# Moving a gated product on the vector engine ahead of the sums it used to follow

## The chip, the cores and the metric

The kernel runs on one core of a Trainium2 chip. The metric is the device time of one execution in microseconds (us), and the number reported is the median over several executions.

## The reference: what is computed

One inference step of a one-layer hybrid decoder. A prompt of 1040 rows and 64 sample rows (8 sequences of 8) go through an RWKV-7 branch and an indexer-selected sparse attention; the two are merged with gates, and a gated ConvFFN with d_ff = 2816 follows. Only the ConvFFN matters here:

```python
def conv_ffn(h, conv_prev, lp):
    u = h @ lp['w_up']
    a, b = u[..., :D_FF], u[..., D_FF:]
    ext = jnp.concatenate([conv_prev.astype(a.dtype), a], axis=1)
    c = lp['conv_b'] + ext[:, 0:T] * lp['conv_w'][0]
    for j in range(1, CONV_W):
        c = c + ext[:, j:j + T] * lp['conv_w'][j]
    y = (jax.nn.gelu(c, approximate=False) * b) @ lp['w_down']
```

Everything is float32.

## The kernel before

The code is written engine by engine, each with its own instruction stream and semaphores (`wait_ge` waits, `then_inc` signals). The last part of the program, `tail`, holds merge, ConvFFN and final norm. It goes through the 1104 rows in three groups of 368 columns. The first two groups run plain matmuls. The third, from 2455 us on, multiplies each 2x2 arrangement of half matrices with seven products of 184 columns instead of eight, in a list of 34 blocks, `BLOCKS3`: an `("up", f)` block makes feature tile f of both halves of the up projection (22 of them), a `("down", c, p)` block adds a chunk of feature tiles into two output tiles (12 of them). The order is up 0 to 8, down chunk 0 (4 blocks), up 9 to 16, down chunk 1, up 17 to 21, down chunk 2. Block numbers n below count from 0: block n is up n for n from 0 to 8, blocks 9 to 12 are down, 13 to 20 up, 21 to 24 down, 25 to 29 up, 30 to 33 down.

**TensorE, `block3(n)`.** In order, with four matmuls (k = 0 to 3) each, three in the last down chunk: A1 (into bank A), B1 (bank B), D1, A2, B2, E, D2. Bank B is used twice in a block. B2 may start when VectorE has read B1 out of it:

```python
pe.wait_ge(sum_made[2], n + 1)
pe.wait_ge(b_taken, 2 * n + 1)
product(BANK_B, ws[:, 2], mix(2), False).then_inc(b_made, 1)
```

**VectorE.** The loop over n that the diff touches. `take2(n)` adds bank B to a kept part and gives the bank back (`b_taken`). `weight_sum(dve, n + 1, 1)` and `(…, 3)` make two of the four summed weights of the next block; the other two are GpSimd's. `take3(n)` reads B2, `take_rest(n)` reads E and D2 and, for an up block, signals `a_right`: tile f of the convolution's input is then complete. `convolve(f)` does two of the three taps, in place in `CC[:, f % 2]`. `multiply(n)` waits for the Gelu of tile f (`curved3`) and for GpSimd's half of the other factor (`right_done`), multiplies the two into `HB`, and for odd f does four more combinations of the finished pair of tiles, at 184 columns each with drains between (`pair_done`). Up to now `convolve(f)` stood at the head of the next block's turn and `multiply` after the two weight sums, save in block 30, the first of the last down chunk.

**ScalarE.** In block n: `first_tap` (the tap with the bias, after `a_right`), `keep1(n)` (copies A1), `curve3` (the Gelu, after VectorE's `conv3`), `keep5(n)` (copies D1), `left_a(n)` for an up block.

**GpSimd.** In block n: `keep_last`, `edge` for an up block, its two weight sums for block n + 1, and `right(n)`, after `take3(n)`.

**SyncE** loads the weights of block n + 3 when D2 of a block behind has been made; three buffers.

Of the kernel before, what the change touches and what calls it, by code (L numbers as in the profile page):

```python
# [1789 lines left out]
BLOCKS3 = []  # L1790
# [35 lines left out]
def tail(nc, I, S, M, soon, gates, yr_dram, ya_dram, v_out, conv_out, y, ident):  # L1826
# [5 lines left out]
    with ExitStack() as sc:  # L1832
# [99 lines left out]
        def weight_sum(eng, n, j):  # L1932
            raw, ws = raw_at(n), sums_at(n)
            if j in (0, 2):
                eng.wait_ge(raw_in[n % 3], 16 * (n // 3 + 1))
                if n >= 2:
                    eng.wait_ge(d_made, 2 * n - 2)
            else:
                eng.wait_ge(sum_made[j // 2 if j == 1 else 1], n + 1)
            if j == 0:  # L1940
                eng.tensor_tensor(ws[:, 0], raw[:, 2], raw[:, 3], ALU.add).then_inc(sum_made[0], 1)
            if j == 1:
                eng.tensor_tensor(ws[:, 1], ws[:, 0], raw[:, 0], ALU.subtract).then_inc(sum_made[1], 1)
            if j == 2:
                eng.tensor_tensor(ws[:, 2], raw[:, 0], raw[:, 2], ALU.subtract).then_inc(sum_made[2], 1)
            if j == 3:
                eng.tensor_tensor(ws[:, 3], raw[:, 1], ws[:, 1], ALU.subtract).then_inc(sum_made[3], 1)

        with nc.Block() as block:
# [693 lines left out]
            def _(dve):  # L2643
# [49 lines left out]
                def total(n, t):  # L2693
                    if n >= BY_PE and 1 <= t < LAST + (n == 5):
                        dve.wait_ge(squared, KD * n + t + 1)
                        dve.tensor_tensor(TOTAL[:, :], TOTAL[:, :], SQ[:, t % 2, :], ALU.add)
                        dve.drain().then_inc(totalled, 1)
# [120 lines left out]
                def convolve(f):  # L2818
                    dve.wait_ge(tapped, f + 1)
                    for j in (1, 2):  # L2820
                        dve.scalar_tensor_tensor(CC[:, f % 2, :], AA[:, f % 2, j:j + 384], cw[:, j, f:f + 1],  # L2821
                                                 CC[:, f % 2, :], ALU.mult, ALU.add)
                        dve.drain()
                    dve.drain().then_inc(conv3, 1)

                def multiply(n):
                    f = BLOCKS3[n][1]
                    q = f // 2
                    hb = HB[:, q % 5]
                    to = hb[:, 2 * (f % 2):2 * (f % 2) + 2, :].rearrange("p e n -> p (e n)")  # L2830
                    dve.wait_ge(curved3, f + 1)
                    dve.wait_ge(right_done, n + 1)
                    dve.tensor_tensor(to[:, 0:PW], CC[:, f % 2, 0:PW], BB[:, f % 2, 0:PW], ALU.mult)
                    dve.tensor_tensor(to[:, PW:W].rearrange("p (b q) -> p b q", q=QS),
                                      CC[:, f % 2, PW:PW + 80].rearrange("p (b q) -> p b q", q=10)[:, :, 2:10],
                                      BB[:, f % 2, PW:W].rearrange("p (b q) -> p b q", q=QS), ALU.mult)
                    dve.drain().then_inc(multiplied, 1)
                    if f % 2:
                        dve.tensor_tensor(hb[:, 4], hb[:, 1], hb[:, 0], ALU.subtract)
                        dve.tensor_tensor(hb[:, 6], hb[:, 3], hb[:, 1], ALU.subtract)  # L2840
                        dve.drain()
                        dve.tensor_tensor(hb[:, 5], hb[:, 3], hb[:, 4], ALU.subtract)
                        dve.drain()
                        dve.tensor_tensor(hb[:, 7], hb[:, 2], hb[:, 5], ALU.subtract)
                        dve.drain().then_inc(pair_done, 1)  # L2845

                def take2(n):
                    dve.wait_ge(a_taken, 2 * n + 1)
                    dve.wait_ge(b_made, 2 * n + 1)
                    dve.tensor_tensor(part2[:, n % 2, :], part1[:, n % 2, :], BANK_B[:, 0:H], ALU.add).then_inc(b_taken, 1)  # L2850
                    if BLOCKS3[n][0] == "down":
                        x = X1[:, 2 * BLOCKS3[n][2], half[1]]
                        dve.drain()
                        dve.tensor_tensor(x, x, part2[:, n % 2, :], ALU.add)

                def take3(n):
                    if BLOCKS3[n][0] == "down":
                        x = X1[:, 2 * BLOCKS3[n][2], half[0]]
                        dve.wait_ge(a_made, 2 * n + 2)
                        dve.tensor_tensor(x, x, BANK_A[:, 0:H], ALU.add).then_inc(a_taken, 1)  # L2860
                    dve.wait_ge(b_made, 2 * n + 2)
                    if n >= 2:
                        dve.wait_ge(right_done, n - 1)
                    dve.tensor_tensor(part3[:, n % 2, :], part1[:, n % 2, :], BANK_B[:, 0:H], ALU.add).then_inc(b_taken, 1)
                    dve.drain()

                def take_rest(n):
                    what = BLOCKS3[n]
                    if what[0] == "up":
                        f = what[1]  # L2870
                        dve.wait_ge(e_made, n + 1)
                        dve.tensor_tensor(BB[:, f % 2, half[0]], part3[:, n % 2, :], BANK_E[:, 0:H],
                                          ALU.add).then_inc(e_taken, 1)
                        dve.wait_ge(d_made, 2 * n + 2)
                        if f >= 2:
                            dve.wait_ge(conv_last, f - 1)
                        m = PW - H
                        dve.tensor_tensor(AA[:, f % 2, 2 + H:2 + PW], part2[:, n % 2, 0:m], BANK_D[:, 0:m], ALU.add)
                        dve.tensor_tensor(AA[:, f % 2, 306:386].rearrange("p (b q) -> p b q", q=10)[:, :, 2:10],
                                          part2[:, n % 2, m:H].rearrange("p (b q) -> p b q", q=QS),  # L2880
                                          BANK_D[:, m:H].rearrange("p (b q) -> p b q", q=QS), ALU.add).then_inc(d_taken, 1)
                        dve.drain().then_inc(a_right, 1)
                    else:
                        t = 2 * what[2]
                        x, z = X1[:, t + 1, half[0]], X1[:, t, half[1]]
                        dve.tensor_tensor(x, x, part3[:, n % 2, :], ALU.add)
                        dve.drain()
                        dve.wait_ge(e_made, n + 1)
                        dve.tensor_tensor(x, x, BANK_E[:, 0:H], ALU.add).then_inc(e_taken, 1)
                        dve.wait_ge(d_made, 2 * n + 2)  # L2890
                        dve.tensor_tensor(z, z, BANK_D[:, 0:H], ALU.add).then_inc(d_taken, 1)
                        if what[1] == 2:
                            dve.drain().then_inc(x1_done, 2)

                def gain(p):
                    for t in (2 * p, 2 * p + 1):
                        if t % 2:
                            dve.wait_ge(right_done, NBL - 3 + p)
                        dve.tensor_scalar(XN[:, t, :], X1[:, t, :], gains[:, 1, t:t + 1], None,
                                          ALU.mult).then_inc(gained, 1)  # L2900
# [66 lines left out]
                    total(2 * g + 1, KD - 1)  # L2967
                    scale(2 * g + 1)
                for n in range(NBL):
                    after_up = n > 0 and BLOCKS3[n - 1][0] == "up"  # L2970
                    at_once = BLOCKS3[n] == ("down", 2, 0)
                    if after_up:
                        convolve(BLOCKS3[n - 1][1])
                        if at_once:
                            multiply(n - 1)
                    take2(n)
                    if BLOCKS3[n][0:2] == ("down", 2) and BLOCKS3[n][2]:
                        p = BLOCKS3[n][2] - 1
                        gain(p)
                        for t in (2 * p, 2 * p + 1):  # L2980
                            total(5, t)
                    if n + 1 < NBL:
                        weight_sum(dve, n + 1, 1)
                        weight_sum(dve, n + 1, 3)
                    if after_up and not at_once:
                        multiply(n - 1)
                    take3(n)
                    take_rest(n)
                gain(3)
# [188 lines left out]
```

## Time and profile before

| | us |
|---|---|
| median of 3 runs | 2776.75 |
| lowest and highest | 2774.59, 2779.33 |
| the profiled execution's own time | 2774.59 |
| its span, first to last instruction | 2772.8 |
| busy in the span: TensorE | 2611.5 (94%) |
| busy: VectorE, ScalarE, GpSimd | 1660.3, 765.5, 414.2 |

The rows below are from that one execution. A line of the timeline gives start and duration in us, then engine, source line, operation, and output and inputs; a number in brackets is the engine's idle time before it and who ended that. Many matmul records on one line stand for consecutive ones; each call of a float32 matmul leaves two records.

### The profile page before, as it was taken

To read this page: it belongs to the slowest core of one execution; us is meant where nothing else is said; L and a number is where in the kernel's file an instruction comes from. 1 tells how busy PE (TensorE), PEld (TensorE's weight loads), DVE (VectorE), ACT (ScalarE), POOL (GpSimd) and SP (SyncE) were. 2 spreads that over 40 slices of the span, in tenths; PEclk is the share of its full clock that TensorE was granted. 3 is DMA by queue.
4 is the path that set the end of the run, shared out by engine and by line. 5 is a ranking of instruction groups with operands and counts; after the bars stand their busy time and mean duration, and the time that the engine had idled before them with its cause. 6 is when DMAs were issued, how large, how long until landed. Compare 5 with 4: busy or idle time off the path is not lost. (4 is left out here: it accounts for less than half of the span.)

```text
span 2772.8 us, 47722 instructions
## 1 busy us (share of the span) xinstructions
PE 2611.5 (94%) x18832; PEld 1731.1 (62%) x18832; DVE 1660.3 (60%) x3150; ACT 765.5 (28%) x1624; POOL 414.2 (15%) x525
## 2 busy tenths in 40 slices
PE   8998999999997977889889999999999999999997
PEld 5554566666654323778755666655656666579997
DVE  2115888864533448676669999977853321356665
ACT  2214322124443553111111332012335421121212
POOL 0000111000000000000000222000345440024442
PEclk9999999999998986999989999999999999999998
DMA  5101121231113440000233333344356662433332
GB/s 216 33 13 41 41 79 72 73 94 36 49 52 119 153 140 16 4 27 12 95 114 115 107 106 110 104 148 150 110 169 213 191 209 100 144 130 122 122 122 71
DMA packets 86207, 278.83 MB, mean 101 GB/s; under 512 B 18520, under 2 KB 42936, under 8 KB 72608
## 3 DMA queue, kind: packets, MB, share of 16 engines
q1 hardware_dynamic: 73952, 224.64, 24.2%
q0 software_dynamic: 12032, 51.14, 5.7%
q8 instruction: 149, 2.44, 0.4%
q14 instruction: 74, 0.61, 0.1%
HBM read 242.79 MB, written 32.16 MB: 99 GB/s over the span
## 5 line engine op out<-in xcount | busy, mean ns | idle before, releaser
L407 PE MATMUL dp_PS<-base,dp_W 128*128 128x368 f32 x1440 | 467.4, 477 | 0.0
L2167 PE MATMUL tl_P<-base,tl_WU 128*128 128x368 f32 x1408 | 442.3, 475 | 5.1 <-DVE base L2706 5.1
L2167 PEld LDWEIGHTS tl_P<-base,tl_WU 128*128 128x128 f32 x1408 | 267.7, 191 | 173.3 <-issue 10.7
L407 PEld LDWEIGHTS dp_PS<-base,dp_W 128*128 128x128 f32 x1440 | 266.6, 191 | 158.3 <-issue 10.3
L2183 PE MATMUL tl_P<-base,tl_WD 128*128 128x368 f32 x704 | 223.1, 474 | 0.0
L148 PE MATMUL pa_PG<-pa_W,base 128*128 128x402 f32 (+1 forms) x576 | 198.7, 505 | 7.9 <-DMA pa_W<-in_w_dsa 7.9
L706 DVE TENSOR_SCALAR_CACHE_REDUCE dp_EQ<-dp_SCORE,dp_trial 128x1024 f32<-128x1024 f32 (+1 forms) x186 | 175.9, 946 | 19.9 <-issue 1.1
L2183 PEld LDWEIGHTS tl_P<-base,tl_WD 128*128 128x128 f32 x704 | 132.2, 190 | 83.2 <-issue 4.1
L148 PEld LDWEIGHTS pa_PG<-pa_W,base 128*128 128x128 f32 (+1 forms) x576 | 107.0, 187 | 94.5 <-issue 14.1
L2647 DVE MAX8 tl_v<-arena 128x8 f32<-128x4100 f32 x32 | 141.8, 4431 | 3.4 <-issue 1.5
L2650 DVE FIND_INDEX8 tl_i<-tl_v,arena 128x8 uint32<-128x4100 f32 x32 | 141.5, 4423 | 0.0
L2653 DVE MATCH_REPLACE8 arena<-tl_v,arena 128x4100 f32<-128x4100 f32 x32 | 141.2, 4413 | 0.0
L2594 POOL DMA_INDIRECT arena<-in_cache_kv,tl_PHT x128 | 123.6, 965 | 109.2 <-PE tl_P L2283 73.2
L2104 PE MATMUL tl_P<-arena 128*128 128x368 f32 x384 | 124.3, 486 | 10.6 <-issue 5.6
L2204 PE MATMUL tl_P<-base,arena 128*128 128x184 f32 x722 | 124.2, 323 | 6.6 <-DVEq L2845 5.8
L2116 PE MATMUL tl_P<-base,arena 128*128 128x368 f32 x384 | 120.5, 473 | 1.3 <-issue 1.3
L2204 PEld LDWEIGHTS tl_P<-base,arena 128*128 128x128 f32 x722 | 116.2, 193 | 7.4 <-DVEq L2845 6.1
L2104 PEld LDWEIGHTS tl_P<-arena 128*128 128x128 f32 x384 | 75.0, 196 | 59.2 <-issue 14.4
L2345 POOL TENSOR_TENSOR base<-tl_T 128x368 f32<-128x368 f32 x34 | 28.8, 848 | 508.0 <-ACTq L2426 507.8
L2116 PEld LDWEIGHTS tl_P<-base,arena 128*128 128x128 f32 x384 | 72.7, 190 | 48.0 <-issue 1.8
L2204 PE MATMUL tl_P<-arena 128*128 128x184 f32 x592 | 100.9, 322 | 0.5 <-DVE arena L2813 0.5
L2378 ACT ACTIVATE arena<-base 128x368 f32<-128x368 f32 x44 | 22.1, 509 | 269.6 <-DVEq L2690 107.5
(447 smaller groups left out, 4071.6 us busy)
## 6 DMA issues: line engine op xcount, KB each, us to landing
tl_WU<-in_wu SPq DMA_DIRECT2D x58, 1024.0 KB, 4.9
tl_WD<-in_wd SPq DMA_DIRECT2D x32, 704.0 KB, 4.2
dp_W<-in_w_rw SPq DMA_DIRECT2D x15, 1024.0 KB, 5.0
arena<-in_wb SPq DMA_DIRECT2D x24, 512.0 KB, 3.8
arena<-in_wo SPq DMA_DIRECT2D x24, 512.0 KB, 3.8
gates<-dp_PX SPq DMA_DIRECT2D x16, 552.0 KB, 3.4
arena<-gates SPq DMA_DIRECT2D x48, 184.0 KB, 3.9
arena<-in_wu SPq DMA_DIRECT2D x8, 1024.0 KB, 4.9
```

The source lines that it names most:

```text
L148: last = pe.matmul(PG[0:n, c, 0:NC4], xT[:, k, r:r + n], W[:, c, k, :], start=k == 0, stop=k == KD - 1)
L407: last = pe.matmul(bank(f)[:, 0:w], W[:, t // 2 % 2, k, 128 * (t % 2):128 * (t % 2) + 128], xT[:, k, c:c + w], start=k == 0, stop=k == KD - 1)
L706: dve.tensor_scalar(EQ[0:n, 0:m], scored_of(j), values(n, x), None, op, ALU.add, accum_out=result[0:n, x:x + 1])
L2104: last = pe.matmul(out[:, 0:W], WM[:, i % 2, o:o + 128], YT[:, j, k, :], start=k == 0, stop=k == 3)
L2116: last = pe.matmul(out[:, 0:W], WM[:, i % 2, 128 * k:128 * k + 128], MT[:, k, :], start=k == 0, stop=k == KD - 1)
L2167: last = pe.matmul(out[:, 0:W], WU[:, i % 2, o:o + 128], XN[:, k, :], start=k == 0, stop=k == KD - 1)
L2183: last = pe.matmul(out[:, 0:W], WD[:, i % 3, 128 * e:128 * e + 128], HT[:, f, :], start=f == 0, stop=f == NF - 1)
L2204: last = pe.matmul(out[:, 0:H], weights[:, k, :], moving(k), start=first and k == 0, stop=k == kk - 1, skip_group_check=True)
L2594: pool.indirect_dma_start(out=KV[:, n % 16, t, :], out_offset=None, in_=I["cache_kv"], in_offset=bass.IndirectOffsetOnAxis(ap=PHT[:, 64 * ...
L2647: dve.max(v8[:, :], SC)
L2650: dve.max_index(i8[:, :], v8[:, :], SC)
L2653: dve.match_replace(SC, v8[:, :], SC, TAKEN)
```

## The change

In VectorE's loop over the blocks, `multiply(n - 1)` moves from behind the two weight sums of block n + 1 (and so behind `take2(n)`) to right behind `convolve`, ahead of `take2(n)`, in every block that follows an up block. In block 30 it stood there before. Nothing else is changed.

```diff
                 for n in range(NBL):
-                    after_up = n > 0 and BLOCKS3[n - 1][0] == "up"
-                    at_once = BLOCKS3[n] == ("down", 2, 0)
-                    if after_up:
+                    if n and BLOCKS3[n - 1][0] == "up":
                         convolve(BLOCKS3[n - 1][1])
-                        if at_once:
-                            multiply(n - 1)
+                        multiply(n - 1)
                     take2(n)
                     if BLOCKS3[n][0:2] == ("down", 2) and BLOCKS3[n][2]:
                         p = BLOCKS3[n][2] - 1
@@
                     if n + 1 < NBL:
                         weight_sum(dve, n + 1, 1)
                         weight_sum(dve, n + 1, 3)
-                    if after_up and not at_once:
-                        multiply(n - 1)
                     take3(n)
                     take_rest(n)
```

## Rows read from the trace of the kernel before

**Rows 1.** Windows: busy time of each engine, then TensorE's granted clock, DMA share.
```profile
2455.00:2761.00 306.00, 296.48 (x1866) 295.16 (x1866) 199.79 (x415) 59.92 (x145) 127.56 (x196) 0.98 0.32 107
...
2460.70:2724.90 264.20, 263.40 (x1678) 262.83 (x1678) 171.55 (x352) 51.12 (x125) 116.64 (x182) 0.99 0.33 114
```

**Rows 2.** TensorE's waits between 2460.7 and 2724.9: total, times, longest.
```profile
PE tl_P L2204 <- DVE arena L2850: 0.6, 1, 0.6
PE tl_P L2204 <- DVE arena L2813: 0.5, 1, 0.5
```

**Rows 3.** Timeline of block 4, where the tile f = 3 is finished.
```profile
2495.88 1.41 PE L2204 MATMUL tl_P<-base,tl_WU 128*128 128x184 f32 x8
2496.08 0.28 DVE L2878 TENSOR_TENSOR tl_T<-arena,tl_P 128x120 f32<-128x120 f32 x1 [0.90 <-PE tl_P L2204]
...
2497.31 0.62 DVE L2821 SCALAR_TENSOR_TENSOR base<-tl_T,arena,base 128x384 f32<-128x384 f32 x1 [0.82 <-ACT base L2492]
...
2499.01 1.58 POOL L1945 TENSOR_TENSOR arena<-arena 128x512 f32<-128x512 f32 x1
...
2499.58 0.52 ACT L2497 ACTIVATE base<-base 128x384 f32<-128x384 f32 x1 [1.94 <-DVEq L2824]
...
2499.71 0.35 DVE L2850 TENSOR_TENSOR arena<-arena,tl_P 128x184 f32<-128x184 f32 x1 [0.24 <-issue]
2499.97 1.17 DVE L1943 TENSOR_TENSOR arena<-arena 128x512 f32<-128x512 f32 x1
...
2500.86 1.41 PE L2204 MATMUL tl_P<-arena 128*128 128x184 f32 x8
...
2501.79 0.47 DVE L2833 TENSOR_TENSOR base<-base 128x304 f32<-128x304 f32 x1
...
2504.17 0.35 DVE L2864 TENSOR_TENSOR arena<-arena,tl_P 128x184 f32<-128x184 f32 x1 [0.19 <-issue]
```

**Rows 4.** Timeline of block 3, where the tile f = 2 is finished.
```profile
2487.15 1.41 PE L2204 MATMUL tl_P<-base,tl_WU 128*128 128x184 f32 x8
...
2493.14 0.47 DVE L2833 TENSOR_TENSOR base<-base 128x304 f32<-128x304 f32 x1
...
2493.93 0.35 DVE L2864 TENSOR_TENSOR arena<-arena,tl_P 128x184 f32<-128x184 f32 x1 [0.19 <-issue]
```

**Rows 5.** Timeline of block 9, the first down block, and the start of block 10.
```profile
2539.51 1.41 PE L2204 MATMUL tl_P<-base,tl_WU 128*128 128x184 f32 x8
...
2544.67 0.52 ACT L2497 ACTIVATE base<-base 128x384 f32<-128x384 f32 x1 [3.40 <-DVEq L2824]
2544.80 0.35 DVE L2850 TENSOR_TENSOR arena<-arena,tl_P 128x184 f32<-128x184 f32 x1 [0.72 <-issue]
...
2545.29 1.49 PE L2204 MATMUL tl_P<-base,arena 128*128 128x184 f32 x8 [0.63 <-DVE arena L2850]
...
2546.61 1.41 PE L2204 MATMUL tl_P<-base,tl_WU 128*128 128x184 f32 x8
...
2549.11 1.41 PE L2204 MATMUL tl_P<-base,tl_WU 128*128 128x184 f32 x8
```

**Rows 6.** Timeline of block 30, where the product already stands ahead of everything.
```profile
2728.09 0.52 ACT L2497 ACTIVATE base<-base 128x384 f32<-128x384 f32 x1 [2.46 <-DVEq L2824]
2728.65 0.47 DVE L2833 TENSOR_TENSOR base<-base 128x304 f32<-128x304 f32 x1 [0.67 <-ACT base L2497]
...
2730.93 4.05 PE L2204 MATMUL tl_P<-base,arena 128*128 128x184 f32 x12 [5.81 <-DVEq L2845]
```

**Rows 7.** Timeline of block 0: a weight sum of VectorE's with GpSimd idle.
```profile
2463.92 0.69 DVE L1943 TENSOR_TENSOR arena<-arena,tl_WU 128x512 f32<-128x512 f32 x1
```

**Rows 8.** Timeline of TensorE: two stalls of over 2 us elsewhere in the program.
```profile
1349.10 0.46 PE L1357 MATMUL rc_LV<-rc_Z,rc_MV 64*64 64x64 f32 x16 [2.26 <-DVE rc_Z L1662]
...
2064.03 1.78 PE L2262 MATMUL tl_P<-ident,arena 128*128 128x128 f32 x8 [2.17 <-DMA arena<-in_cache_kv,tl_PHT]
```

**Rows 9.** Windows right behind these two stalls (the clock is the column before the DMA share).
```profile
1349.20:1352.20 3.00, 3.00 (x116) 2.74 (x116) 2.11 (x6) 0.60 (x1) 0.00 (x0) 1.00 0.02 5
...
2064.20:2067.60 3.40, 3.40 (x12) 2.57 (x11) 0.00 (x0) 1.65 (x4) 2.79 (x3) 0.50 0.99 408
```

## The prediction

> **What bounds the kernel now.** I read the page first, for where TensorE is busy, then the windows of the stage that the change touches, then who TensorE waited for there, and last the timeline of single blocks, since the change only reorders work inside one. The 34 blocks fill 2455 to 2761 us. In the long middle of them TensorE is busy 263.4 of 264.2 us at a granted clock of 0.99 [rows 1], and of all its waits there two are left, 0.6 and 0.5 us [rows 2]. So every microsecond of this stage is TensorE's, VectorE is busy only 171.6 of 264.2, and its order hardly matters as long as it answers in time. What is to be seen in [rows 3, 4] is how close the answers are. The A1 products of blocks 3 and 4 start 8.73 us apart (2487.15, 2495.88), seven products of 1.247.
>
> I put A for the start of a block's A1, which is also the end of D2 of the block before. In block 4, A is 2495.88 [rows 3]. VectorE reads D2 from A + 0.20, ScalarE's first tap follows, `convolve` starts at A + 1.43, the Gelu at A + 3.70, `take2` (L2850) at A + 3.83, and B2 starts at A + 4.98 (2500.86). `take2` needs 0.49 us from its start until TensorE can go (2544.80 to 2545.29, the one place where TensorE waited for it [rows 5]), so bank B is free at A + 4.32: TensorE has 0.66 us of slack. That slack is what covers everything on VectorE ahead of `take2`.
>
> **The change part by part.** It adds and removes no instruction. It moves 21 calls of `multiply` (22 up blocks; the call in block 30 stood there already) from behind `take2` and the weight sums to the front of `take2`. Behind the moved wait on the Gelu, queued on VectorE, is now `take2`, and for `take2` waits B2 on TensorE; behind B2 stand E and D2, and for D2 the next block's convolution. No DMA issue and no queue of SyncE or GpSimd is passed.
>
> *What comes ahead of take2.* First the wait for the Gelu. In block 30, where the product already stands so, the multiplication starts 0.56 us after the Gelu starts (2728.09, 2728.65 [rows 6]). Then the product: 0.79 us for even f from its first instruction to the next step's (2493.14 to 2493.93 [rows 4]), and 2.38 us for odd f, with the four combinations of the pair (2501.79 to 2504.17 [rows 3]). Then 0.49 for `take2` and the release.
>
> *Even f, in an up block (f = 0, 2, 4, 6, 10, 12, 14, 18, 20: nine).* B2 starts at A + 3.70 + 0.56 + 0.79 + 0.49 = A + 5.54 instead of A + 4.98: 0.56 us later.
>
> *Odd f (1 to 19: ten).* A + 3.70 + 0.56 + 2.38 + 0.49 = A + 7.13: 2.15 us later.
>
> *Even f, in a down block (f = 8 and 16, blocks 9 and 21: two).* There the Gelu starts at 2544.67 = A + 5.16, as GpSimd's sums run earlier against the convolution; B2 moves to A + 5.16 + 0.56 + 0.79 + 0.49 = A + 7.00 from A + 5.78 (2545.29, which already held 0.63 of waiting [rows 5]): 1.22 later, where I take 1.15, since block 9 already pays a slow restart.
>
> These delays do not overlap in time: from B2 three products (3.74 us) lead to D2, and from there the whole chain starts anew at the next A. So a block's delay is paid in full, and the slack of the next block doesn't take it back. A restart costs a little more: the eight records after the 0.63 us stall in block 9 take 1.32 us to the next product instead of 1.247 (2545.29 to 2546.61 [rows 5]), 0.08 for each of 19 blocks. Sum so far: 10 x 2.23 + 9 x 0.64 + 2 x 1.15 = 22.3 + 5.8 + 2.3 = 30.4 us.
>
> *Contention with GpSimd.* The product's start, A + 4.26, falls into GpSimd's second weight sum, which ends at A + 4.71 (2499.01 + 1.58 [rows 3]). What this costs shows on VectorE's own weight sum L1943: 1.17 us in block 4, where it starts at 2499.97 and shares 0.62 us with GpSimd, against 0.69 with GpSimd idle [rows 3, 7]: 0.48 for 0.62 of overlap. For 0.45 of overlap that is 0.35; as VectorE is idle for 0.56 us just before, GpSimd may be through sooner, which takes off up to the difference. Bounds 0 and 0.45 for each of 19 blocks (in the down blocks GpSimd is through), taken 0.25: 4.8 us. What moves the other way, that the weight sums now fall outside GpSimd's, gains nothing: they have until the next block's B1.
>
> The Trainium skill ("SBUF — State Buffer", section "SBUF: two separate sides") calls the port pair that VectorE and GpSimd share an exclusive lock, held for the whole instruction, and counts VectorE operations with two SBUF inputs among those that take it. The product has two SBUF inputs and `take2` one. By that rule the product would stand until GpSimd's sum has ended, 0.45 in each block, so 8.6 us in place of 4.8.
>
> *TensorE's clock.* TensorE will now idle ten times for about 2.4 us (2.15 + 0.25) and twice for 2.0. Two stalls of the trace are nearest: after 2.17 us idle the granted clock was 0.50 for the next 3.4 us (1.2 in place of 2.4 GHz), after 2.26 us idle it stayed at 1.00 [rows 8, 9]. The one that fell was in this same part of the program (`tl_P`), the other in an earlier one (`rc_LV`). 3.4 us at half the clock cost 1.7 us. Nearly all of it falls on B2, E and D2, which are on the chain. I take five to six falls of 1.6 us net, 8.8 us; the bounds are none and twelve of 1.7, 20.4 us.
>
> *What might be gained.* The product is finished earlier by some 2 us, and `pair_done` with it, but TensorE waits for that only in block 30 (5.81 us [rows 6]), where nothing is moved. All waiting in the middle of the stage was 1.1 us [rows 2].
>
> Sum: 30.4 + 4.8 + 8.8 = 44.0 us. Against the profiled execution's own 2774.59 (its span is 2772.8, 1.8 us lie around it) that is 2818.6; the median of the runs shown is 2.2 us above the profiled execution, so 2776.75 + 44 = 2820.8 for a median.
>
> **The rivals.** A change within 0.2% (5.6 us) is about what a measurement of this kernel can't tell from none.
>
> *Stalls and falling clock (my forecast).* +36 to +60: 30.4 plus contention, and two to twelve falls. For it: the chain above, the 2.17 us stall. 0.57.
>
> *Stalls, the clock holds.* +28 to +36, about 2811. For it: the 2.26 us stall that left the clock at 1.00. Against: ten chances, each longer than both. 0.25.
>
> *The convolution speeds up as things shift.* One tap took 0.62 us alone; the two together take 2.16 with GpSimd's sums beside. If GpSimd came behind, some 0.8 us a block would be saved: even blocks would not stall, odd ones 1.35 us, in all +14 to +28. Against: GpSimd and ScalarE start from the same `a_right`, so the overlap moves along. 0.06.
>
> *It does nothing.* VectorE would have to reach `take2` in the 0.66 us of slack; the wait for the Gelu and the shortest product take 0.56 + 0.79. Only if the Gelu were on other work already done. Within 5.6 us: 0.03.
>
> *Faster.* One mechanism: the 5.81 us wait ahead of block 30 and the half clock behind it (12 records in 4.05 us, where 8 take 1.25) go, if the earlier product of tile 20 brings tile 21's forward. Worth up to 8 us; it decides only if the stalls stay under 2.5 us in sum. Tile 21's chain starts from D2 of block 29, not from tile 20. 0.02.
>
> *Much slower.* If each fall of the clock lasts twice as long, or brings on the next, +60 to +90. 0.07.
>
> **How the numbers follow.** The likeliest case gives 2821. The range takes the sum's bounds: from about 28 us (30.4 with little off for the restart, no contention, no fall) to 59.4 (8.6 of contention, 20.4 of clock): 2805 to 2836. It holds the first two cases, 0.82. Faster 0.02, same 0.03, slower 0.95.
>
> **What would show it.** In the profile after, B2 in every block behind an up block should wait for L2850, about 0.6 to 0.9 us for even f and 2.1 to 2.5 for odd f, some 1.9 in the two down blocks, 30 to 35 us in sum; L2833 should wait 0.67 us or so for the Gelu (L2497) in 22 blocks, and be longer than 0.47 where GpSimd's L1945 runs. Pairs of up blocks should take 20.2 to 21 us instead of 17.46, more where the clock fell. Block 30 and the parts before 2455 us should be unchanged. I am wrong if `take2` isn't what B2 waits for last, if the convolution isn't 2.27 us long from its start to the Gelu's, or if the clock falls much more, or less, often than in half of the long stalls.

## The result, and the profile after

The changed kernel takes 2819.01 us in the median of 4 runs (2814.49 to 2826.68), against 2775.67 us (4 runs, 2771.55 to 2779.33) for the kernel before: ratio 1.016, 95% interval 1.013 to 1.019. It is slower by 43.3 us.

The profiled execution took 2841.95 us (span 2840.1), 23 us over that median. This is not the change, which acts from block 1 on: block 0 already starts at 2484.34 us in place of 2457.39. Most of that, 21 us, was lost between 2064 and 2103 us, for the greater part in waits of 0.7 to 2.0 us before single matmuls, for which the profile names nobody. The timed runs are 15 to 27 us shorter. So stages are compared here from the first matmul of block 0 to the end of the span: 315.4 us before (2457.39 to 2772.8), 355.8 after (2484.34 to 2840.1), +40.4 us.

Who TensorE waited for, over the program's last part (2455 to 2850 us; total, times, longest). Before, the first of these was 0.6 us, once, in the middle of the stage [rows 2].
```profile
PE tl_P L2204 <- DVE arena L2850: 32.4, 21, 2.4
PE tl_P L2204 <- DVEq L2845: 5.8, 1, 5.8
PE tl_P L2204 <- ACTq L2396: 3.0, 1, 3.0
```
All 21 moved products show, and TensorE waits for exactly the line named, L2850, which is `take2`. Block 30's 5.8 us is as it was [rows 6], but what follows it is not: its next twelve records, which took 4.05 us, now take 3.52.
```profile
2799.72 3.52 PE L2204 MATMUL tl_P<-base,arena 128*128 128x184 f32 x12 [5.81 <-DVEq L2845]
```
Nothing was moved there. TensorE's clock is down behind this stall in every kernel that leaves it standing, and comes back sooner or later: over these kernels block 30 takes 14.0 to 15.6 us (15.4 before, 14.0 after), and block 0, which also starts behind a stall, 12.3 to 13.9 (12.3 before, 13.0 after). The stage figures carry this. From the start of block 1 to the start of block 30, where the change acts, the time goes from 254.3 to 295.5 us, +41.1.

One odd block of the kernel after (block 4, tile 3), from the timeline; it answers to [rows 3].
```profile
2529.68 1.41 PE L2204 MATMUL tl_P<-base,tl_WU 128*128 128x184 f32 x8
...
2532.82 1.59 POOL L1945 TENSOR_TENSOR arena<-arena 128x512 f32<-128x512 f32 x1
...
2533.39 0.52 ACT L2497 ACTIVATE base<-base 128x384 f32<-128x384 f32 x1 [1.94 <-DVEq L2824]
...
2533.95 0.79 DVE L2833 TENSOR_TENSOR base<-base 128x304 f32<-128x304 f32 x1 [0.67 <-ACT base L2497]
...
2536.65 0.35 DVE L2850 TENSOR_TENSOR arena<-arena,tl_P 128x184 f32<-128x184 f32 x1 [0.19 <-issue]
...
2536.91 0.68 DVE L1943 TENSOR_TENSOR arena<-arena 128x512 f32<-128x512 f32 x1
...
2537.14 1.49 PE L2204 MATMUL tl_P<-arena 128*128 128x184 f32 x8 [2.32 <-DVE arena L2850]
```
A is 2529.68. The Gelu still starts at A + 3.71; the product starts 0.56 behind it, and its first instruction takes 0.79 us where it took 0.47, as GpSimd's L1945 runs until 2534.41 (2532.82 + 1.59). `take2` comes at A + 6.97 instead of A + 3.83, and B2 0.49 behind it, at A + 7.46 instead of A + 4.98. VectorE's own weight sum has become shorter by as much as the product has grown and more, 0.68 for 1.17, which is worth nothing.

An even block: TensorE's rows from D2 of block 4 to A1 of block 6. The line of sixteen records holds D2 of block 4 and A1 of block 5, which starts at 2540.96.
```profile
2539.71 2.66 PE L2204 MATMUL tl_P<-base,arena 128*128 128x184 f32 x16
...
2546.84 2.73 PE L2204 MATMUL tl_P<-arena 128*128 128x184 f32 x16 [0.73 <-DVE arena L2850]
...
2550.65 1.41 PE L2204 MATMUL tl_P<-base,tl_WU 128*128 128x184 f32 x8
```
Block 4 takes 11.28 us (2529.68 to 2540.96), block 5 takes 9.69, where each took 8.73 [rows 3, 4].

The clock. Windows of 3.5 us, each set 0.3 us behind the end of one of the ten long stalls; the clock is the column before the DMA share. Four of ten are shown, the other six have 1.00.
```profile
2514.80:2518.30 3.50, 3.50 (x17) 3.50 (x16) 1.19 (x3) 0.00 (x0) 0.57 (x1) 0.65 0.00 0
2537.40:2540.90 3.50, 3.50 (x24) 3.50 (x24) 1.58 (x4) 0.00 (x0) 0.57 (x1) 1.00 0.00 0
...
2699.20:2702.70 3.50, 3.50 (x16) 3.50 (x16) 1.23 (x3) 0.00 (x0) 0.57 (x1) 0.64 0.00 0
2757.40:2760.90 3.50, 3.50 (x16) 3.50 (x15) 1.16 (x3) 0.00 (x0) 0.57 (x1) 0.61 0.00 0
```
After three stalls of 2.3 us the clock was down for most of the window, with 16 or 17 matmul records where 24 pass at the full clock; after the other seven (six of the same length, one of 2.44 us) it was not. On the chain that ended last, the 24 records from B2 to D2 take 5.67 us with a fall and 3.99 without:
```profile
2514.50 5.67 PE tl_P L2204 x24
...
2525.86 3.99 PE tl_P L2204 x24
```
So a fall costs 1.68 us here, three of them 5.0.

### The profile page after: what moved, and what is told of

Its sections match the earlier page's. It is cut to its first block and busy times, and to the rows that moved or that the text cites. A ratio compares the mean times of both kernels' runs of the same rounds, so it can differ in the third digit from the quotient of the medians.

```text
span 2840.1 us, 47722 instructions
## 1 busy us (share of the span) xinstructions
PE 2629.2 (93%) x18832; PEld 1739.1 (61%) x18832; DVE 1661.1 (58%) x3150; ACT 765.0 (27%) x1624; POOL 413.1 (15%) x525
## 3 DMA queue, kind: packets, MB, share of 16 engines
q8 instruction: 149, 2.44, 0.3%
## 5 line engine op out<-in xcount | busy, mean ns | idle before, releaser
L2204 PE MATMUL tl_P<-arena 128*128 128x184 f32 x592 | 107.0, 335 | 29.8 <-DVE arena L2850 29.2
L2204 PEld LDWEIGHTS tl_P<-arena 128*128 128x128 f32 x592 | 98.3, 199 | 35.1 <-issue 34.0
L2104 PEld LDWEIGHTS tl_P<-arena 128*128 128x128 f32 x384 | 75.0, 196 | 59.2 <-issue 14.5
```

Source lines behind the costliest of these rows:

```text
L2104: last = pe.matmul(out[:, 0:W], WM[:, i % 2, o:o + 128], YT[:, j, k, :], start=k == 0, stop=k == 3)
L2204: last = pe.matmul(out[:, 0:H], weights[:, k, :], moving(k), start=first and k == 0, stop=k == kk - 1, skip_group_check=True)
```

## The experiments

Ten kernels were run. The stage column is from block 0's first matmul to the end of the span, as above (315.4 for before); in the runs with extra matmuls, those ahead of block 0 do not count. The column behind it is the part of blocks 1 to 29 alone (254.3 for before), which leaves out how soon the clock comes back in blocks 0 and 30. Both are from one profiled execution of each kernel. The stalls are TensorE's ahead of B2 in up blocks; block 29 has less (0.18 us in the change), as its shorter weight sums let the Gelu start earlier.

| kernel | ratio to before (95%) | stage less before's, us | blocks 1 to 29 alone, us | stalls, even / odd, us | long stalls with a fall |
|---|---|---|---|---|---|
| the change | 1.016 (1.013 to 1.019) | +40.4 | +41.1 | 0.73 / 2.32 | 3 of 10 |
| wait_only | 1.0015 (1.0005 to 1.0026) | +1.1 | +0.9 | none | |
| after_take2 | 1.0001 (0.9992 to 1.001) | -0.8 | -0.1 | none | |
| pair_late | 1.0069 (1.0052 to 1.0087) | +20.9 | +20.4 | 0.73 / 0.73 | |
| odd_only | 1.012 (1.0101 to 1.0138) | +33.6 | +31.9 | none / 2.32 | 4 of 10 |
| even_only | 1.0045 (1.0029 to 1.006) | +11.5 | +11.1 | 0.80 / none | |
| pool_later | 1.0188 (1.0168 to 1.0208) | +52.7 | +54.1 | 0.41 / 3.11 | 7 of 10 |
| pool_behind | 1.012 (1.0104 to 1.0135) | +32.9 | +33.6 | 0.40 / 2.00 | 2 of 10 |
| after_fill | 1.0128 (1.0109 to 1.0146) | +35.0 | +35.5 | 0.73 / 0.36 | none |
| before_fill | 0.9984 (0.9972 to 0.9997) | -2.5 | 0.0 | none | |
| best | 0.9972 (0.9959 to 0.9985) | -6.6 | -1.3 | none | |

**The wait alone.** In the kernel before, the wait for the Gelu is put ahead of `take2` and the product stays where it was.
```diff
                         if at_once:
                             multiply(n - 1)
+                        else:
+                            dve.wait_ge(curved3, BLOCKS3[n - 1][1] + 1)
```


> The kernel before, with one wait added: VectorE waits for the Gelu (curved3) ahead of take2, but the product itself stays behind the weight sums. My theory: take2 goes from A + 3.83 to A + 4.26 us, bank B is free at A + 4.75, still ahead of B2's A + 4.98, so nothing in the 19 up blocks and 0.4 us in each of the two down blocks: +0.9 us, the same as before within noise. Rival, that the wait itself is the price: 21 x 0.5, about +10 us, with TensorE waiting for L2850 in each of those blocks.

Blocks 1 to 29 grow by 0.9 us, as expected, 0.4 in each of the two down blocks behind an up block (9 and 21): the single wait for L2850 goes from 0.63 to 1.1 us and a second one appears. The timed ratio, about 4 us with an interval from 1.4 to 7, is somewhat above that; 10 us are excluded.
```profile
PE tl_P L2204 <- DVE arena L2850: 1.7, 2, 1.1
```

**The product forward, but behind take2.**
```diff
                     take2(n)
+                    if after_up and not at_once:
+                        multiply(n - 1)
...
                         weight_sum(dve, n + 1, 3)
-                    if after_up and not at_once:
-                        multiply(n - 1)
```


> The product moved forward, but only to right behind take2, ahead of the two weight sums. Theory (what counts is the place against take2, since B2 waits for bank B): 0, within 2 us of before, and the product's first instruction is longer (about 0.8 us in place of 0.47) beside GpSimd's sum. Rival, that the delayed weight sums cost the time: +30 us or more, as in the change, with TensorE waiting for L1943 or L1947.

Nothing: the ratio is 1.0001 and TensorE's list of waits is the one of before. The product's first instruction does take 0.79 us here too, beside GpSimd's sum, and costs nothing. The step past the weight sums is free; the step past `take2` costs the whole 43 us.

**Only the product in front, the pair's combinations behind.**
```diff
-                    if f % 2:
+                    if f % 2 and BLOCKS3[n + 1] == ("down", 2, 0):
                         pair(f)
...
                         weight_sum(dve, n + 1, 3)
+                    if n and BLOCKS3[n - 1][0] == "up" and BLOCKS3[n - 1][1] % 2 and BLOCKS3[n] != ("down", 2, 0):
+                        pair(BLOCKS3[n - 1][1])
```


> The change, but the four combinations of a finished pair (odd tiles) stay behind the weight sums; only the product stands ahead of take2. Theory: each of the ten odd blocks then costs what an even one costs, 0.97 us, so 19 x 0.97 + 2 x 1.15 = +21 us, TensorE's stalls all about 0.73 us and the clock at 1.00 through the up blocks. Rival, that the pair combinations are not what makes odd blocks dear (the clock, or waits behind): over +30 us.

+20.4 us in blocks 1 to 29; the stalls of the up blocks are 0.72 or 0.73 us, but for block 28 (1.06) and block 29 (0.18), and the clock falls behind none. The combinations of the ten odd tiles, 1.59 us each, with the falls they bring, are half of the change's price.

**The odd and the even tiles alone.** The condition `at_once` is widened to odd, or to even, tiles.
```diff
-                    at_once = BLOCKS3[n] == ("down", 2, 0)
+                    at_once = BLOCKS3[n] == ("down", 2, 0) or (after_up and BLOCKS3[n - 1][1] % 2 == 1)
```


> Only the ten products of odd tiles (with their combinations) stand ahead of take2, the even ones as before. Theory: delays of single blocks add up: 10 x 2.56 = 25.6 us and two to six falls of TensorE's clock of 1.3 us or so, +28 to +34 us. Rival, that slack comes back in the even blocks between: +15 us or less.

> Only the products of even tiles stand ahead of take2 (nine in up blocks, two in down blocks), the odd ones as before. Theory: 9 x 0.97 + 2 x 1.15 = +11 us, no fall of the clock. Together with the odd ones alone this gives the whole change; rival, that they do not add up: under +5 or over +18 us.

In blocks 1 to 29, +31.9 with four falls (1.55 to 1.68 us each, 6.4 in sum), so 25.5 without, and +11.1. Together that is 36.6 without falls; the change has 41.1 less three falls, 36.1. The delays add up, and nothing comes back in the blocks between. (The half microsecond over is that the even stalls are 0.80 us in `even_only` and 0.73 in the change.)

**GpSimd's second weight sum held back until the product.** The change, and in GpSimd's loop:
```diff
                         weight_sum(pool, n + 1, 0)
+                        if n and BLOCKS3[n - 1][0] == "up" and BLOCKS3[n][0] == "up":
+                            pool.wait_ge(multiplied, BLOCKS3[n - 1][1] + 1)
                         weight_sum(pool, n + 1, 2)
```


> The change, and GpSimd holds its second weight sum back until the product is done, so that it no longer runs beside the product nor beside the end of the second tap. Theory (contention is a term of its own): the product's first instruction falls from 0.79 to 0.47 us, worth 0.3 us in 19 blocks, 6 us, and up to as much again from the tap: +28 to +36 us against before. Rival, that the longer product is not from GpSimd: no difference from the change, about +41 to +43; another rival, that the late sum delays the next block: more than the change.

A miss: 54.1 us over before in blocks 1 to 29, 13 more than the change. Even blocks did gain the 0.32 us (stall 0.41 for 0.73), but `multiplied` is signalled ahead of the pair's combinations, and the sum now ran beside those. The timeline of an odd block:
```profile
2549.59 0.48 DVE L2835 TENSOR_TENSOR base<-base 128x304 f32<-128x304 f32 x1 [0.67 <-ACT base L2497]
...
2550.30 1.26 POOL L1945 TENSOR_TENSOR arena<-tl_WU 128x512 f32<-128x512 f32 x1 [1.81 <-DVEq L2839]
2550.32 1.46 DVE L2841 TENSOR_TENSOR base<-base 128x184 f32<-128x184 f32 x1
...
2551.70 0.34 DVE L2842 TENSOR_TENSOR base<-base 128x184 f32<-128x184 f32 x1
...
2553.58 4.41 PE L2204 MATMUL tl_P<-arena 128*128 128x184 f32 x16 [3.10 <-DVE arena L2852]
```
The product is back at 0.48 us. The first combination, started 0.02 us behind GpSimd, took 1.46 us where its twin takes 0.34: 1.12 us more, for 1.24 us beside GpSimd. Odd stalls grew to 3.1 us, about 10 x 0.79 more, less some 8 x 0.32 of the even ones: 5.3 us. The rest, 7.8 us, is the clock's. Seven of ten stalls brought a fall in place of three, and one, in block 26, cost 3.05 us, nearly twice the usual 1.68.

**Held back until take2.** The wait in the diff above is `pool.wait_ge(b_taken, 2 * n + 1)`.

> The change, and GpSimd holds its second weight sum back until take2 is done, so that it runs neither beside the product nor beside the pair's combinations. In the run before (held back only until the product) even blocks stalled 0.41 us in place of 0.73 and odd ones 3.1 in place of 2.32, with the first combination 1.46 us long in place of 0.35. Theory (contention moves with GpSimd's sum): even blocks 0.41 us, odd ones 2.0, so 19 x 0.32 = 6 us less than the change in the stage, before the clock, +35 to +38 us against before. Rival, that holding the sum back delays the next block: as the change or more, with TensorE waiting for L1945.

As the theory has it: 0.40 and 2.00 us, and 7.5 us less than the change in blocks 1 to 29: 18 x 0.32 = 5.8 and a fall less, 1.7 (block 29 had almost no contention to lose). Contention with GpSimd was a term of its own, 5.8 us. This is a point of the same theory and not a remedy, as `take2` still comes late.

**TensorE kept busy through the odd stalls.** The change, with matmuls of 184 columns into a free bank; nobody reads them.
```diff
+                def fill(k, w):
+                    for _ in range(k):
+                        pe.matmul(K1[:, 0:w], ones[:, :], KGT[:, 0].rearrange("p m c -> p (m c)")[:, 0:w],
+                                  start=True, stop=True, skip_group_check=True)
...
                     pe.wait_ge(sum_made[2], n + 1)
+                    if n and BLOCKS3[n - 1][0] == "up" and BLOCKS3[n - 1][1] % 2 and what[0] == "up":
+                        fill(6, H)
                     pe.wait_ge(b_taken, 2 * n + 1)
```


> The change, with six matmuls of 184 columns that nobody reads (1.9 us, into a free bank) put into TensorE's stall ahead of B2 in the ten odd blocks. They change no result. Theory (part of the price is TensorE's clock): no fall of the clock in these blocks, and 3 to 6 falls of 1.3 us less, so +35 to +38 us against before, 3 to 8 less than the change. Rival, that the falls cost nothing: as the change.

The granted clock over blocks 1 to 29 is 1.00, against 0.98 in the change (kernel with fillers first, then the change, windows):
```profile
2472.00:2761.00 289.00, 276.25 (x1741) 270.65 (x1740) 166.93 (x343) 50.46 (x122) 115.92 (x179) 1.00 0.31 105
```
```profile
2498.00:2792.00 294.00, 261.64 (x1616) 256.35 (x1615) 166.38 (x341) 50.45 (x122) 115.93 (x179) 0.98 0.30 103
```
Blocks 1 to 29 are 5.6 us shorter than the change's: 5.0 for three falls of 1.68 that did not come, and 0.06 in each odd block. B2 starts within 0.1 us of where it did; TensorE works instead of standing. The timed ratios (1.0128 and 1.016) differ the same way, with intervals that overlap.

**The same on the kernel before.** Eight such matmuls ahead of block 0, sixteen in block 30 ahead of the wait for `pair_done`:
```diff
+                pe.wait_ge(evacuated, TS)
+                fill(8, H)
                 for r in range(3):
                     pe.wait_ge(freed[r], uses[r])
-                pe.wait_ge(evacuated, TS)
...
+                        if what[1] == 2 and what[2] == 0:
+                            fill(16, H)
                         pe.wait_ge(pair_done, CHUNKS[what[1]][1] // 2)
```


> The kernel before, with matmuls that nobody reads in the two long stalls of this stage: eight ahead of block 0, sixteen in block 30 ahead of B1. Theory: the clock stays at 1.00 behind both, worth 1.4 us at block 0 and 2.9 at block 30: -4 to -5 us, 0.15%, the stage from block 0's first matmul on shorter by that. Rival, that the clock falls all the same or costs nothing: 0.

Half of it. Block 30 goes at the full clock (12 records in 2.14 us where they took 4.05 [rows 6]; of the 2.8 us gained there, 1.3 is that block 30 takes 15.4 us in before and 14.1 in most kernels), but at block 0 a second stall of 1.86 us followed behind A1, and the clock was down behind that instead:
```profile
2461.39 1.49 PE L2209 MATMUL tl_P<-base,tl_WU 128*128 128x184 f32 x8 [0.48 <-issue]
2464.74 4.44 PE L2209 MATMUL tl_P<-arena 128*128 128x184 f32 x16 [1.86 <-DVE arena L2821]
```
The stage is 2.5 us shorter, the ratio 0.9984 (0.9972 to 0.9997).

**A version that beats both.** From these: fillers also behind A1 of block 0 (five), thirteen in block 30, and GpSimd's sums kept off VectorE's way in the three down blocks behind an up block, where they ran beside the convolution.
```diff
+                        if n and BLOCKS3[n - 1][0] == "up" and BLOCKS3[n][0] == "down":
+                            if BLOCKS3[n][1] == 2:
+                                pool.wait_ge(pair_done, NF // 2)
+                            else:
+                                pool.wait_ge(conv3, BLOCKS3[n - 1][1] + 1)
                         weight_sum(pool, n + 1, 0)
```


> The kernel before with TensorE kept busy over this stage's stalls by matmuls that nobody reads (eight ahead of block 0, five behind its A1, thirteen in block 30) and GpSimd's weight sums held back behind the convolution in blocks 9 and 21 and behind the pair in block 30. Theory: no fall of the clock, 2.9 + 1.4 us; the stalls of 0.6 us in blocks 9 and 21 go, 1.2 us; the convolution of tile 21 shorter by 1.2 us: the stage 6 to 7 us shorter than before, 0.2%, 2769 where before gives 2775. Rival, that a late weight sum starts a new stall in blocks 10, 22 or 31: the stage as in the run with fillers alone (2.5 us shorter) or longer.

2768.5 us in the median of 8 runs against 2777.07, ratio 0.9972 (0.9959 to 0.9985); the stage is 6.6 us shorter than before's: 4.0 in block 30, 1.4 in block 0, 1.3 between. In block 30 the two taps together take 1.32 us where they took 2.52, and GpSimd's sum starts when the pair is done:
```profile
2722.24 1.32 DVE L2835 SCALAR_TENSOR_TENSOR base<-tl_T,arena,base 128x384 f32<-128x384 f32 x2 [0.82 <-ACT base L2501]
...
2726.52 2.14 PE L2209 MATMUL tl_P<-base,arena 128*128 128x184 f32 x12 [0.56 <-DVEq L2859]
2726.54 1.00 POOL L1941 TENSOR_TENSOR arena<-tl_WU 128x384 f32<-128x384 f32 x1 [4.69 <-DVEq L2859]
```
No fall of the clock is left in the blocks, and no stall above 0.66 us. Apart from `before_fill`, no run shows these parts one by one.

## Why the prediction was right

The median is 2819.0 for a forecast of 2821, the difference +43.3 for +44. By its steps:

- *B2 waits for take2, and take2 for the product.* Shown: 21 waits for L2850 and nothing new, 32.4 us (30 to 35 forecast). With the product one step later, behind `take2`, the price is gone; with the wait alone it is 1.1 us.
- *The wait for the Gelu costs 0.56 us, the products 0.79 and 2.38.* Stalls of 0.73 and 2.32 us; the block periods of 9.69 and 11.28 are 0.96 and 2.55 over 8.73, for 0.89 and 2.48 forecast with contention and restart. `pair_late`, `odd_only` and `even_only` show each part by itself. Block 29 was forecast like the other even ones and grew by only 0.41 us.
- *Delays are paid in full and add up.* The two halves, without falls, give 36.6 for the change's 36.1; the slack of the even blocks takes nothing back.
- *Down blocks.* The size was right (1.2 us each), a detail not: I expected stalls of 1.9 us in both, and block 21 has 1.31, as it had hardly any of block 9's 0.63 to start from.
- *Contention with GpSimd, 0.25 us a block, 4.8 in all.* It was 0.32 in 18 of the 19 blocks, 5.8 us. This term was mis-sized: I let GpSimd get ahead in the idle moment, and it did not (L1945 took 1.59 us, as before). The product's start came 0.46 us before GpSimd's end and took 0.32 longer, so 0.14 less than the overlap; in `pool_later` 1.12 us were lost for 1.24. The weight sum that the prediction took its rate from, 0.48 for 0.62 [rows 3], also lost the overlap less 0.14, so that an overlap of 0.45 gives 0.31 and not 0.35 with a discount. The rule of the Trainium skill ("SBUF — State Buffer", section "SBUF: two separate sides"), that the shared port pair is held for a whole instruction, gave 0.45 a block: right in kind, and 0.12 to 0.14 us too dear each time.
- *The clock, 5 to 6 falls of 1.6 us.* The mechanism was right: `after_fill` removes 5.6 us, 5.0 of them falls, by nothing but work in the stalls. The size was off: three falls of 1.68 us, 5.0 and not 8.8. What I took for a near coin toss with ten throws was three in ten in this execution and four in `odd_only`; falls in much less than half of the stalls were a sign of being wrong that the prediction had named, and three of ten is close to it. The timed runs, 3 us above the stage's figure, may have had more falls: the mean clock of each whole execution (0.960 to 0.963) can't tell in which stage.
- *Block 30 unchanged.* Its wait was, its time not: 1.4 us shorter in this execution, as the clock came back sooner. Block 0 took 0.7 us longer. The prediction had no term for either.

That the median came within 1 us is in part luck. The two errors are opposite in sign (+1.0 and -3.8), the traced stage is 3.6 us below the forecast's 44, and the interval of the timed difference runs from 36 to 53 us.

## What to carry to other kernels

Where the reader of a bank gives it back, everything put ahead of that reader on its engine is on the matrix engine's path as soon as it exceeds the slack; here the slack was 0.66 us and could be read from one block. Put what nobody waits for (a product for a later chunk) behind what somebody waits for (the emptying of a bank), even if its operands are ready first. A stall of 2 us costs more than itself when the clock falls behind it, so a recurring stall is worth filling even if it can't be removed.

## What the runs showed of the hardware

How often the clock falls behind a stall grew with the stall. These are single executions. In blocks 1 to 29 there is dense float32 work on both sides of each stall:

| length of the stall | falls |
|---|---|
| 0.2 to 1.1 us (all kernels, blocks 1 to 29) | none |
| 1.3 to 1.4 us (block 21, six kernels) | none of 6 |
| 1.8 to 1.9 us (block 9, six kernels) | none of 6 |
| 2.00 us (`pool_behind`) | 2 of 10 |
| 2.32 us (the change, `odd_only`) | 3 and 4 of 10 |
| 3.11 us (`pool_later`) | 7 of 10 |
| 5.8 us (block 30, ten kernels without fillers there) | 10 of 10 |

The length alone does not decide: equal stalls with equal work around them went both ways. It need not be chance either, as block 26's stall brought a fall in all four kernels with long stalls and block 6's in none. The work ahead of the stall may count as well: at block 0 of `before_fill` a stall of 1.86 us, behind 1.5 us of matmuls and a stall of 0.48, was followed by a low clock (the first sixteen records in 4.44 us, above). What decides stays open.

And an instruction of VectorE's with two SBUF inputs that starts just behind one of GpSimd's takes 1.46 us instead of 0.34. The later one stands, whichever engine it is on, and the earlier one is not slowed. A block of `pool_behind` has both cases: L1943 starts first and takes 0.68 us, as it does alone; GpSimd's L1945 starts behind it and takes 1.66 in place of 1.26; L1947 starts behind that and takes 1.64 in place of 0.69.
```profile
2538.72 0.68 DVE L1943 TENSOR_TENSOR arena<-arena 128x512 f32<-128x512 f32 x1
2538.89 1.66 POOL L1945 TENSOR_TENSOR arena<-arena 128x512 f32<-128x512 f32 x1 [2.30 <-DVE arena L2852]
...
2539.44 1.64 DVE L1947 TENSOR_TENSOR arena<-arena 128x512 f32<-128x512 f32 x1
```
In every such pair of two-input sums or products here the later one lost the overlap less 0.11 to 0.16 us. `take2`, with one input in SBUF and one in PSUM, lost nothing: 0.35 us with 0.88 of GpSimd's sum still to run [rows 3]. Removing GpSimd from beside the two convolution taps of block 30 took them from 2.52 to 1.32 us. An overlap moved off one instruction lands on the next, and on one that was shorter it costs no less.
